# Two-block transformer kernel on one core: the residual of four layer norms is added into PSUM sums that are still being accumulated

**Profile.** The page is one execution under the profiler, slowest core; times in us unless marked ns, Lnnn a source line. Parts: engine busy times, 40 slices in busy tenths (PEclk is TensorE's granted clock), DMA queues, the critical chain, the costliest instruction groups (busy, mean ns, idle before and its releaser), DMA issues. The chain is left out here.

```text
span 1257.2 us, 18334 instructions
## 1 busy us (share of the span) xinstructions
PE 1242.1 (99%) x7514; PEld 1102.9 (88%) x7514; DVE 932.5 (74%) x1292; ACT 684.2 (54%) x872; POOL 68.2 (5%) x93
## 2 busy tenths in 40 slices
PE   9999999999999999999999999999999999999997
PEld 8878999989988888889998888888888888888886
DVE  6676857875456666577997998788888868788877
ACT  6654444343553444455777655466655574566652
POOL 2000000100000000000003331000000000000000
PEclk9999999999999999999999999999999999999999
DMA  9664545656435665647656654655554744655551
GB/s 294 219 184 144 185 143 188 214 186 209 168 101 170 199 194 178 197 138 219 185 168 210 203 191 151 217 185 201 184 186 138 231 134 134 201 194 179 197 194 41
DMA packets 162595, 227.97 MB, mean 181 GB/s; under 512 B 7853, under 2 KB 123825, under 8 KB 162384
## 3 DMA queue, kind: packets, MB, share of 16 engines
q1 hardware_dynamic: 159392, 216.68, 53.5%
q0 software_dynamic: 2816, 9.52, 2.3%
q10 hardware_dynamic: 304, 0.59, 0.1%
HBM read 225.68 MB, written 1.10 MB: 180 GB/s over the span
## 5 line engine op out<-in xcount | busy, mean ns | idle before, releaser
L1310 DVE TENSOR_TENSOR wlo<-raw,whi 128x2048 fp32r<-128x2048 f32 (+3 forms) x185 | 415.9, 2260 | 113.9 <-ACT whi L830 112.8
L830 ACT ACTIVATE whi<-raw 128x2048 fp32r<-128x2048 f32 (+3 forms) x185 | 345.9, 1883 | 16.0 <-DMA raw<-in_w_xkv 6.1
L2159 PE MATMUL psum<-h_both,whi 128*128 128x512 f32 x714 | 254.7, 396 | 0.0
L2158 PE MATMUL psum<-h_both,wlo 128*128 128x256 f32 x714 | 199.4, 279 | 0.3 <-DVE h_both L1364 0.3
L2125 PE MATMUL psum<-h_both,whi 128*128 128x256 f32 x688 | 195.9, 285 | 0.0
L2127 PE MATMUL psum<-h_both,wlo 128*128 128x256 f32 x688 | 194.6, 283 | 0.0
L2126 PE MATMUL psum<-h_both,whi 128*128 128x256 f32 x688 | 194.6, 283 | 0.0
L2125 PE MATMUL psum<-whi,r_hi 128*128 128x512 f32 x446 | 176.6, 396 | 0.0
L2127 PE MATMUL psum<-whi,r_lo 128*128 128x512 f32 x446 | 173.9, 390 | 0.0
L2126 PE MATMUL psum<-wlo,r_hi 128*128 128x512 f32 x446 | 173.8, 390 | 0.0
L2159 PEld LDWEIGHTS psum<-h_both,whi 128*128 128x128 f32 x714 | 134.0, 188 | 27.6
(11 more groups left out here) (350 smaller groups left out, 1807.1 us busy)
## 6 DMA issues: line engine op xcount, KB each, us to landing
raw<-in_ffn_up SPq DMA_DIRECT2D x40, 1024.0 KB, 5.1
raw<-in_w_in SPq DMA_DIRECT2D x31, 1024.0 KB, 5.8
raw<-in_ssd_in_proj SPq DMA_DIRECT2D x22, 1024.0 KB, 5.4
raw<-in_ffn_down SPq DMA_DIRECT2D x22, 1024.0 KB, 4.9
raw<-in_w_up SPq DMA_DIRECT2D x16, 1024.0 KB, 5.6
raw<-in_w_down SPq DMA_DIRECT2D x16, 1024.0 KB, 4.9
raw<-in_w_xkv SPq DMA_DIRECT2D x8, 1024.0 KB, 5.2
raw<-in_ssd_out_proj SPq DMA_DIRECT2D x8, 1024.0 KB, 5.2
```

Of the source, the lines that this page charges most:

```text
L830: A(whi[u % SLOTS][:, 0:kt * n], raw[u % SLOTS][:, 0:kt * n], ACT.Copy).then_inc(hi_split, 1)
L1310: V.tensor_tensor(wlo[s][:, 0:kt * n], raw[s][:, 0:kt * n], whi[s][:, 0:kt * n].bitcast(F32), ALU.subtract).then_inc(lo_split, 1)
L2158: M(b[:, 0:T], w_lo_k, h_hi[:, k, :], start=False, stop=False)
L2159: return M(b[:, :], w_hi_k, h_both[:, :, k, :], start=False, stop=k == kt - 1)
```

**Starting point.**

| what | value |
|---|---|
| time, three runs | 1258.87, 1258.96, 1260.46 us (median 1258.96) |
| span of the profiled execution (the page shows no other time for it) | 1257.2 us |
| granted TensorE clock, mean | 0.999 |
| TensorE (PE) busy | 1242.1 us, 99% |
| VectorE (DVE) busy | 932.5 us, 74% |
| ScalarE (ACT) busy | 684.2 us, 54% |
| DMA | 181 GB/s mean, 227.97 MB |

**Reference program.**

```python
DN_ALPHA = (2 * DEPTH_2) ** 0.25

def layer_norm(x, g, b):
    xf = x.astype(jnp.float32)
    mu = jnp.mean(xf, axis=-1, keepdims=True)
    var = jnp.mean(jnp.square(xf - mu), axis=-1, keepdims=True)
    return ((xf - mu) * lax.rsqrt(var + LN_EPS) * g.astype(jnp.float32) + b.astype(jnp.float32)).astype(x.dtype)

def conv_ffn(h, up, conv_w, conv_b, down):
    u = causal_depthwise_conv(h @ up, conv_w, conv_b)
    g, val = jnp.split(u, 2, axis=-1)
    return (jax.nn.silu(g) * val) @ down

# second_block, h starts as the first block's output
for i in range(2):
    mix = ssd_mixer(h, ...) if i == 0 else mla_attention(h, ...)     # both end in "@ out_proj"
    h = layer_norm(DN_ALPHA * h + mix, ln_mix_g[i], ln_mix_b[i])
    ff = conv_ffn(h, ffn_up[i], ffn_conv_w[i], ffn_conv_b[i], ffn_down[i])
    h = layer_norm(DN_ALPHA * h + ff, ln_ffn_g[i], ln_ffn_b[i])
```

**Modification.** The layer norm no longer adds the residual. VectorE adds `ALPHA * x` to each of the four PSUM banks earlier, while the sum is open: TensorE closes the accumulation of a bank after one unit, VectorE adds in place (`add_residual`), and TensorE waits for that add (`residual_after`) before it goes on adding to the bank. For the scan's output the adds come behind the first two output units, two banks at a time; for the attention's output around its last steps. In feed-forward layers one bank is done per group: after the x = 0 taps of groups 4 to 7 on VectorE, and TensorE waits for it in `down` of groups 3 to 6, ahead of banks 0 to 3 in that order.

```diff
+RESIDUAL_FROM = 2
...
+            def add_residual(name, unit, places):
+
+                dve.wait_ge(unit_used, at[unit] + 1)
+                for c, t in places:
+                    b = bank[use[name(c, t)][0]][:, :]
+                    V.scalar_tensor_tensor(b, xn[:, t, halves[c]], ALPHA, b, ALU.mult, ALU.add).then_inc(residual_in, 1)
+
-            def layer_norm(name, uses, alpha=ALPHA, lo_name=None, rms=False, piece=None):
+            def layer_norm(name, uses, lo_name=None, rms=False, piece=None):
...
                     if rms:
                         chain(V.scalar_tensor_tensor(b, b, inv_ms[:, t:t + 1], x_, ALU.mult, ALU.add))
-                    else:
-                        chain(V.scalar_tensor_tensor(b, x_, alpha, b, ALU.mult, ALU.add))
                     mark(V.bn_stats(bn[:, t, c, :], b))
...
                     if what == "yT":
                         scaled_part_bank(r_lo, r_hi, ("yT", h), 2 * (h % 4), G_SSD + 2 * h)
+                    for c in range(2):
+                        if (u, n) == (9 + c, 1):
+                            add_residual(so_sum, ("so", 0, c), [(c, 0), (c, 1)])
...
                         ffn_taps(layer, g, x)
+                        if x == 0 and RESIDUAL_FROM + 2 <= g < RESIDUAL_FROM + 6:
+                            i = g - RESIDUAL_FROM - 2
+                            add_residual(lambda c, t: ("ffn", layer, c, t), ("fd", layer, g - 2), [(i % 2, i // 2)])
                     ffn_prod(layer, g)
...
             attend(9)
             lo()
+            ao_sum = lambda c, t: ("ao", c, t)
+            add_residual(ao_sum, ("ao", 0, 0), [(0, 0), (0, 1)])
             attend(10)
+            add_residual(ao_sum, ("ao", 0, 1), [(1, 0), (1, 1)])
...
+            def residual_after(n):
+
+                pe.wait_ge(residual_in, residuals[0] + n)
...
-            def wide_unit(u, x_hi_, x_lo_, tile0, banks, first, final, summed=False):
+            def wide_unit(u, x_hi_, x_lo_, tile0, banks, first, final, summed=False, since=None):
...
                 for t in range(NT):
                     for c in range(2):
+                        turn = None if since is None else since - 2 * t - c
+                        if turn == 1:
+                            residual_after(2 * t + c + 1)
                         for k in range(kt):
                             ts, cs = slice(P * t, P * t + P), slice(512 * c, 512 * c + 512)
                             last = three(banks[c][t][:, :], x_hi_[:, tile0 + k, ts], x_lo_[:, tile0 + k, ts], w_hi[:, k, cs], w_lo[:, k, cs],
-                                         first and k == 0, final and k == kt - 1)
+                                         first and k == 0, (final or turn == 0) and k == kt - 1, turn is not None and turn > 0)
...
+            def residual_first(inner):
+
+
+                def before(t, c, k):
+                    if k == 0:
+                        residual_after(2 * c + t + 1)
+                    inner(t, c, k)
+                return before
...
-                    a_unit(at[("so", q, k)], r_hi, r_lo, 4 * (q % 2), so_banks[k], q == 0, False,
-                           between=lambda n: ssd_step(SSD_PER_UNIT * u + n))
+                    if q == 1:
+                        residual_after(2 * k + 2)
+                    a_unit(at[("so", q, k)], r_hi, r_lo, 4 * (q % 2), so_banks[k], q == 0, q == 0,
+                           between=lambda n: ssd_step(SSD_PER_UNIT * u + n), resumed=q > 0)
...
-                        wide_unit(at[("fd", layer, g)], r_hi, r_lo, 2 * (g % 4), banks, g == 0, False)
+                        wide_unit(at[("fd", layer, g)], r_hi, r_lo, 2 * (g % 4), banks, g == 0, False, since=g - RESIDUAL_FROM)
```

More of the change, by code:

```diff
@@ L620, in build @@
         low_out = sem("low_out")
+        residual_in = sem("residual_in")
         dt_sum, dt_log, dta_ready, cum_row = sem("dt_sum"), sem("dt_log"), sem("dta_ready"), sem("cum_row")
@@ L1905, in group_stats @@
                 return inverse(4, 4 * LN_EPS, True)
+            so_sum = lambda c, t: ("so", c, t)
             dve.wait_ge(s_conv, 16)
@@ L2003, in _ @@
             lo()
-            layer_norm(lambda c, t: ("so", c, t), 3, lo_name="h5")
+            layer_norm(so_sum, 3, lo_name="h5")
             ffn(0)
@@ L2102, in _ @@
             ffn_pads()
-            layer_norm(lambda c, t: ("ao", c, t), 5, lo_name="h7")
+            layer_norm(ao_sum, 5, lo_name="h7")
             ffn(1)
@@ L2110, in _ @@
             M = nc.tensor.matmul
-            halves_normed = [0]
+            halves_normed, residuals = [0], [0]
+            def residual_after(n):
+                pe.wait_ge(residual_in, residuals[0] + n)
             def claim(key):
@@ L2121, in fill, with three @@
                 return filled[use[key][0]]
[L2123 to L2127, removed]
+            def three(o, a_hi, a_lo, b_hi, b_lo, start, stop_, resumed=False):
+                M(o, a_hi, b_hi, start=start, stop=False, skip_group_check=resumed)
+                M(o, a_hi, b_lo, start=False, stop=False, skip_group_check=resumed)
+                return M(o, a_lo, b_hi, start=False, stop=stop_, skip_group_check=resumed)
             def weights(u):
@@ L2171, in both_unit, with a_unit @@
                 last.then_inc(unit_used, 1)
-            def a_unit(u, x_hi_, x_lo_, tile0, banks, first, final, summed=False, ready=None, between=None):
+            def a_unit(u, x_hi_, x_lo_, tile0, banks, first, final, summed=False, ready=None, between=None, resumed=False):
                 w_hi, w_lo, kt, n = weights(u)
@@ L2183, in a_unit @@
                         last = three(banks[t][:, 0:n], x_hi_[:, tile0 + k, ts], x_lo_[:, tile0 + k, ts], w_hi[:, k, :], w_lo[:, k, :],
-                                     first and k == 0, final and k == kt - 1)
+                                     first and k == 0, final and k == kt - 1, resumed)
                     if summed and t == 0:
@@ L2211, in last_two, with last_two_wide @@
                             last = three(banks[c][t][:, :], x_hi_[:, tile0 + k, ts], x_lo_[:, tile0 + k, ts], w_hi[:, k, :], w_lo[:, k, :],
-                                         False, k == kt - 1)
+                                         False, k == kt - 1, True)
                         last.then_inc(bank_summed if t == 0 else unit_used, 1)
-            def last_two_wide(us, ready, x_hi_, x_lo_, tiles, banks, before):
+            def last_two_wide(us, ready, x_hi_, x_lo_, tiles, banks, before, resumed):
                 for t in range(NT):
@@ L2227, in last_two_wide @@
                                 last = three(banks[c][t][:, :], x_hi_[:, tiles[i] + k, ts], x_lo_[:, tiles[i] + k, ts], w_hi[:, k, cs], w_lo[:, k, cs],
-                                             False, (i, k) == (1, kt - 1))
+                                             False, (i, k) == (1, kt - 1), resumed)
                             if (t, c, i) == (1, 1, 0):
@@ L2581, in _ @@
             last_two_wide([at[("down", g)] for g in pair], lambda i: pe.wait_ge(up_lo, pair[i] + 1), r_hi, r_lo,
-                          [2 * (g % 3) for g in pair], mlp_banks, first_tile("h4"))
+                          [2 * (g % 3) for g in pair], mlp_banks, first_tile("h4"), False)
             def lead(name, us, first_key, back_keys):
@@ L2791, in ffn @@
                         pe.wait_ge(f_lo, 11 * layer + g + 1)
-                        wide_unit(at[("fd", layer, g)], r_hi, r_lo, 2 * (g % 4), banks, g == 0, False)
+                        wide_unit(at[("fd", layer, g)], r_hi, r_lo, 2 * (g % 4), banks, g == 0, False, since=g - RESIDUAL_FROM)
+                residuals[0] += 4
                 pair = (FFN_GROUPS - 2, FFN_GROUPS - 1)
                 last_two_wide([at[("fd", layer, g)] for g in pair], lambda i: pe.wait_ge(f_lo, 11 * layer + pair[i] + 1), r_hi, r_lo,
-                              [2 * (g % 4) for g in pair], banks, before_last)
+                              [2 * (g % 4) for g in pair], banks, before_last, True)
+            residuals[0] += 4
             ffn(0, "h5", first_tile("h6"))
@@ L2949, in attend_at @@
                 return between
+            ao_before = residual_first(first_tile("h7"))
             def before_second(t, c, k):
@@ L2953, in before_second @@
                     wait_drained(pe, ("mo", 2 + k // 2))
-                first_tile("h7")(t, c, k)
+                ao_before(t, c, k)
             ao = [[claim(("ao", c, t)) for t in range(NT)] for c in range(2)]
-            a_unit(at[("ao", 0, 0)], r_hi, r_lo, 4, ao[0], True, False, ready=mo_ready, between=attend_at(7))
-            a_unit(at[("ao", 0, 1)], r_hi, r_lo, 4, ao[1], True, False, between=attend_at(9))
+            a_unit(at[("ao", 0, 0)], r_hi, r_lo, 4, ao[0], True, True, ready=mo_ready, between=attend_at(7))
+            a_unit(at[("ao", 0, 1)], r_hi, r_lo, 4, ao[1], True, True, between=attend_at(9))
             last_two([at[("ao", 1, c)] for c in range(2)], r_hi, r_lo, 0, ao, before_second)
+            residuals[0] += 4
```

**After the run.** About level: a run takes 0.45% more time than it did.

The changed kernel takes 1264.84 us (median of four executions, 1263.19 to 1266.39) against 1258.91 us before (four executions, 1258.33 to 1260.46): a ratio of 1.0045 with a 95% interval of 1.0034 to 1.0057. It is slower by about 5.9 us. The profiled execution took 1264.93 us, with a span of 1263.1 us (before 1257.2) and a mean granted TensorE clock of 0.997 (before 0.999). Of the four executions, the shortest (1263.19 us) has a mean clock of 0.999 and the other three 0.997.

The account below looks back on a forecast made before the run. TensorE was taken to bound the kernel: 1258.96 - 2.5 (gains) + 6.2 (two feed-forward stops) + 0.2 (scan and attention) = 1262.9 us. It predicted 1262.8 us, 8 times in 10 between 1260.0 and 1265.2.

Parts of the forecast that it names:

- TensorE bounds the kernel, so only its waits count: Whole kernel: TensorE is busy 99% of the span; removed VectorE work counts only where TensorE or the program's end waits.
- A stop of about 3.1 us a layer: Both feed-forward layers: group 3's down product waits for the first add, behind group 4's x = 0 taps; 3.1 us each.
- VectorE does not bring the shorter norm's lead to that group: Feed-forward group 0: VectorE waits 2.81 us for TensorE's products; otherwise 1256.5 us, with 0.08 for faster by over 0.2%.
- The other three adds of a layer cost nothing: Feed-forward layers, after the stop: TensorE is late enough that the following three adds should cost nothing.
- 1.0 us back at the end: Program end: statistics can begin near 1249.98 us instead of 1251.0, giving back about 1.0 us.
- 1.3 us back after the first feed-forward layer: Transposes after that layer: TensorE waits 1.5 us for normalised halves; shorter norm chains should recover about 1.3 us.
- 0.2 us for the other two norms: The two other norms: they cost TensorE hardly any wait, so a gain of 0.2 us in all.
- 0.2 us of cost in scan and attention: Early adds in the scan and the attention: an allowance of 0.2 us of added time.

**Why the prediction was right, and what it had too small.**

The change moves the residual adds of four layer norms from the norm into sums that are still being accumulated. It made the kernel slower by 5.9 us because, in each of the two feed-forward layers, TensorE must wait for the first early add, and VectorE reaches that add only behind the x = 0 taps of the next group. TensorE went on 3.13 us later for it in each layer; with nothing changed but the add moved ahead of the taps, the kernel took 1257.30 us instead of 1264.84, faster than the 1259.21 us that the old kernel took beside it.

- **TensorE bounds the kernel, so only its waits count.** Right. The change left VectorE's busy time nearly alone (930.1 us against 932.5) and TensorE's count of matmuls untouched, and the time followed TensorE's stops.
- **A stop of about 3.1 us a layer**, reckoned from TensorE's start of group 3's `down` at 864.03 us and the end of the taps at 866.41 plus an add of 0.69. Right: the product started 3.13 and 3.14 us later, of which the trace counts 2.96 and 2.97 us as wait. How long the wait is follows from two paces: VectorE 15.46 us a group, TensorE 16.6. With the adds one group later the counted wait was 1.81 us, two groups later 0.64 us and the kernel at 1259.02 us.
- **VectorE does not bring the shorter norm's lead to that group**, because in group 0 it waits for products of TensorE. Right: in the changed kernel VectorE comes 0.33 us earlier to group 0 and waits 3.14 us there instead of 2.81, so that its taps start at 807.25 us in both kernels; the taps of group 4 start at 864.62 us, before the change at 864.61.
- **The other three adds of a layer cost nothing.** Right: TensorE waits for an add twice in all, once a layer.
- **1.0 us back at the end.** Right: the last matmul is 6.91 us late, the end of the span 5.9. VectorE now waits 0.71 us for the last matmul before its statistics.
- **1.3 us back after the first feed-forward layer.** The term was too large: 0.83 us. One of the two waits of transposes remains, 0.9 us long, and what stands right before it, VectorE's weighing and scaling of one half after the other, is not part of what the change took out: the two sets of transposes start 1.52 us apart in both traces.
- **0.2 us for the other two norms, and 0.2 us of cost in scan and attention.** The balance came out near nothing, but both terms were too small. In the scan two early adds on VectorE stand ahead of statistics on which a later wait of TensorE hangs; that wait was 0.86 us instead of 0.34, and TensorE lost about 0.5 us (read from the traces; no run took the scan's adds out alone). The norm behind the scan gave back 0.26 us and the one behind the attention about 0.3. With only those early adds kept the kernel took 1258.81 us against 1259.21, which is no difference that could be told from nothing.
- **What the sum left out: the clock.** The forecast of 1262.8 us took a stop to cost its own length. In the profiled execution the granted clock then fell to 0.50 for a while, and TensorE lost another 1.68 us in the first layer; in the second, where the clock held, 0.09 us. With matmuls put in to fill the stop, on another chip, the time was 1262.95 us, steady within 0.6 us, with the clock at 0.999 to 1.0; the whole change beside it took 1266.40 us. Of the four executions behind the 1264.84 us, the one with a mean clock of 0.999 took 1263.19 us. So the forecast's sum is close to what the change costs at full clock, and the rest of the measured 1264.84 us, about 2 us, is the clock. That the median still lay between the forecast's bounds of 1260.0 and 1265.2 us is in part luck: they were not set for the clock, and the 1266.40 us of the same kernel on that chip lie above them. The Trainium skill, in "TensorE: Matmul & The Clock Gate", section "What's actually happening", says that the array's clock is gated to half by default and that activity releases it. The traces agree: 0.50 and 1.00 are the two levels that occur in them, and the filled stop kept 1.00.

The rival that closing and resuming the sums in itself costs time is refuted by the kernel with the add ahead of the taps: it closes and resumes as many sums, and is 1.9 us faster than the old kernel. What stays open is which stops bring the clock down: in the second layer a stop of 2.97 us did not in one execution, and one of 2.96 us did in another.

**What to carry to other kernels.**

Work that is moved off the end of a stage into an earlier one needs a place where its engine already waits: an in-order engine's place for it must lie ahead of what the consumer is about to need, not merely in the right group. So set the producer's and the consumer's times side by side for every group; where one engine is slowly catching up on the other, the same wait is 3 us in one group and 0.6 us two groups on. And count a stop of TensorE as longer than it looks, since the clock may be at half afterwards; here that cost 1.7 to 2.9 us more.

**What the runs showed of the hardware that had not been expected.**

A stop of about 3 us can cost TensorE 1.7 to 2.9 us more behind it: matmuls of 512 columns start 0.43 us apart instead of 0.227 while the granted clock is 0.50. The clock also fell behind waits shorter than 2 us. With the adds one group later, it was at half after a wait of 1.81 us, and in the kernel with the feed-forward residual back in the norm it fell after two waits of under 1 us close together, 0.68 and 0.86 us at the transposes behind the first feed-forward layer, where matmuls of 384 columns went from 0.17 to 0.32 us apart:

```profile
979.98 0.33 PE L2145 MATMUL psum<-whi,h_both 128*128 128x384 f32 x1
980.16 0.33 PE L2146 MATMUL psum<-wlo,h_both 128*128 128x384 f32 x1
...
981.35 0.66 PE L2262 MATMUL psum<-cst,xn 128*128 128x128 f32 x4 [0.68 <-DVE xn L1490]
982.87 0.66 PE L2262 MATMUL psum<-cst,xn 128*128 128x128 f32 x4 [0.86 <-DVE xn L1490]
983.53 0.41 PE L2145 MATMUL psum<-whi,h_both 128*128 128x384 f32 x1
983.79 0.34 PE L2146 MATMUL psum<-wlo,h_both 128*128 128x384 f32 x1
...
985.18 0.52 PE L2145 MATMUL psum<-whi,h_both 128*128 128x384 f32 x1
985.50 0.52 PE L2146 MATMUL psum<-wlo,h_both 128*128 128x384 f32 x1
```

That the two waits brought it down is not shown: the old kernel's profiled execution has them too, 0.69 and 0.86 us, and its clock stayed at 1.00. The executions of the kernel with the residual back in the norm spread over 2.3 us (1258.34 to 1260.63), and the old kernel's, which has both waits, over 2.8 us (1258.21 to 1261.00). With the add ahead of the taps, and with the adds two groups later, one of the two waits is gone, and ten executions of each lie within 0.8 us. That the missing wait is the reason was not tried by itself.
